# Decode attention: whole cached rows in three buffers, a signal for the first piece, later merge and gate loads, output weights split inside the prompt's units

## What was changed

1. Sequence d goes to buffer d mod 3; the third one (`ck2`, `nk2`) lies where the gate weights and the last columns of `yT6` are put later. Keys and values of a row come in one load. The load of d+3 is issued when the values of d have been used; sequence 0 is loaded in unit 22, 1 in unit 23, 2 after the last unit.
2. The half partitions of the third dilation group now take four neighbouring rows (`4*hi : 4*hi+4`) instead of every second one; the mask follows.
3. The second group's rows come first and have a semaphore of their own; the first two batches of key transposes wait for that alone, the third for the rest. The separate wait for values falls away.
4. The merge's first load moves from before the sequences to behind the load of sequence 4; gate rows 5 to 7 are loaded behind sequence 5 and rows 0 to 4 after the values of sequence 5 have been used, instead of one row per sequence. They are split in the order 5, 6, 7, 0 to 4, three and five instead of four and four.
5. The output weights come in three loads during units 1, 8 and 9. They are split in the long units 9, 11, 13 and 15, two rows in each, instead of beside the sequences.
6. The loop over sequences is unrolled.

```diff
-        WO5 = (1, PT, PT + 1, 2 * PT)
-        ROWS5 = {NSEQ - 4: (4, 5), NSEQ - 3: (6, 7)}
+        WO5 = {1: slice(0, 2), PT: slice(2, 4), PT + 1: slice(4, KT)}
+        ROWS5 = {PT + 1: 0, PT + 3: 2}
...
+        def cache_landed(d):
+            return (ck_landed[0], ck_landed[1], vp_landed[0])[d % 3], (0, 0, 96)[d % 3] + 16 * (d // 3 + 1)
+        def others_landed(d):
+            return (vp_landed[1], v_landed[0], v_landed[1])[d % 3], (256, 384, 384)[d % 3] + 96 * (d // 3 + 1)
...
-            def load_sequence(i, d, part):
-                cs = slice(part * KVH * HD, (part + 1) * KVH * HD)
-                sp.dma_start(ck[:, sl, 0, cs], c1[:, cs]).then_inc(landed[sl], 16)
-                sp.dma_start(ck[:, sl, 1:5, cs], c2.rearrange("(i r) n -> i r n", r=4)[:, :, cs]).then_inc(landed[sl], 16)
+            def load_sequence(d):
+                landed, rest = cache_landed(d)[0], others_landed(d)[0]
+                to, own = cached(d), newest(d)
+                sp.dma_start(to[:, 1:5, :], c2.rearrange("(i r) n -> i r n", r=4)).then_inc(landed, 16)
                 for hi in range(2):
-                    sp.dma_start(ck[64 * hi:64 * hi + 64, sl, 5:9, cs],
-                                 c3.rearrange("(i r) n -> i r n", r=16)[:, hi:8:2, cs]).then_inc(landed[sl], 16)
+                    sp.dma_start(to[64 * hi:64 * hi + 64, 5:9, :],
+                                 c3.rearrange("(i r) n -> i r n", r=16)[:, 4 * hi:4 * hi + 4, :]).then_inc(rest, 16)
+                sp.dma_start(to[:, 0, :], c1).then_inc(rest, 16)
...
             def sample(i, d):
-                sp.dma_start(wg6[:, one, :], wg_src[:, one, :]).then_inc(wg_landed[0], 16)
-                sp.wait_ge(f4["so_full"], turn_of(i, 2, d + 1))
-                if d < NSEQ - 2:
-                    load_sequence(i, d + 2, 1)
+                sp.wait_ge(f4["so_full"], d + 1)
+                if d + 3 < NSEQ:
+                    load_sequence(d + 3)
+                if d == 1:
+                    load_merge(sp, 0)
+                if d == 2:
+                    load_wide(slice(5, KT))
+                if d == NSEQ - 3:
+                    load_wide(slice(0, 5))
                 elif d == NSEQ - 2:
                     load_merge(sp, 1)
...
-                if d < NSEQ - 4:
-                    sp.wait_ge(f4["ktr_full"], turn_of(i, 14, 7 * (d + 3)))
-                    load_sequence(i, d + 4, 0)
...
@@ section4_scalar, body of a unit
+                    if un in ROWS5 and j in (0, 4):
+                        row = bass.ds(turn_of(i, 2, ROWS5[un] + j // 4), 1)
+                        for x, cs in halves():
+                            last = act.copy(wh5[x][:, row, :], wo5[:, row, cs])
@@ section4_vector, body of a unit (both taken out of sample)
+                    if un in ROWS5 and j in (2, 6):
+                        for x, cs in halves():
+                            last = dve.tensor_tensor(wl5[:, row, cs], wo5[:, row, cs], wh5[x][:, row, :].bitcast(F32), ALU.subtract)
...
@@ section4_tensor
             def turn_keys(i, d, batches):
                 if 0 in batches:
-                    pe.wait_ge(ck_landed[sl], turn_of(i, 112, 112 * (d // 2 + 1)))
+                    pe.wait_ge(*cache_landed(d))
                 for k in batches:
+                    if k == 2:
+                        pe.wait_ge(*others_landed(d))
```

More of the change, by code:

```diff
@@ L93, in shape_constants @@
     for a in range(4):
-        parts.append(np.where((2 * a + k // 64) == t, 0, NEG) + 0.0 * k)
+        parts.append(np.where((a + 4 * (k // 64)) == t, 0, NEG) + 0.0 * k)
     c["smask"] = np.concatenate([p + np.zeros((P, p.shape[1])) for p in parts], 1)
@@ L231, in trunk_kernel @@
         kn0 = placed("kn0", 146048, [P, KVH * HD])
+        ck2 = placed("ck2", 51200, [P, 9, 2 * KVH * HD])
+        nk2 = placed("nk2", 93696, [NGR * DSEQ, 2 * KVH * HD])
         gain = keep("gain", [P, D])
@@ L1125, in trunk_kernel @@
             full added low_ready""".split()}
+        WIDE = (5, 6, 7, 0, 1, 2, 3, 4)
         in5 = tile_landed
@@ L1218, in wide_high @@
         def wide_high(act, k):
-            act.wait_ge(wg_landed[0], X0 + 16 * (k + 1))
+            act.wait_ge(wg_landed[0], X0 + (16 if k > 4 else 32))
             act.activation(wgh6[:, k, :], wg6[:, k, :], ACT.Copy, scale=gk[:, LAST0, k:k + 1]).then_inc(wh_ready, 1)
         def wide_low(dve, k):
-            dve.wait_ge(wh_ready, W6 + k + 1)
+            dve.wait_ge(wh_ready, W6 + WIDE.index(k) + 1)
             dve.scalar_tensor_tensor(wgl6[:, k, :], wg6[:, k, :], gk[:, LAST0, k:k + 1], wgh6[:, k, :].bitcast(F32),
@@ L1497, in gates @@
                     if t == 0 and x == 0:
-                        pe.wait_ge(wl_ready, W6 + k + 1)
+                        pe.wait_ge(wl_ready, W6 + WIDE.index(k) + 1)
                     high, low = (h_tile(t)[:, y, k, :] for y in range(2))
@@ L1572, in sequences @@
         def sequences(eng, body):
[L1574 to L1577, removed]
+            for d in range(NSEQ):
                 body(None, d)
@@ L1592, in rows4, with cached, newest @@
             return x[bass.ds(res, 1), at:at + 64, :].rearrange("r p n -> (r p) n")
+        def cached(d):
+            return ck2[:, :, :] if d % 3 == 2 else ck[:, d % 3, :, :]
+        def newest(d):
+            return nk2[:, :] if d % 3 == 2 else nk[:, d % 3, :]
+        def cache_landed(d):
+            return (ck_landed[0], ck_landed[1], vp_landed[0])[d % 3], (0, 0, 96)[d % 3] + 16 * (d // 3 + 1)
+        def others_landed(d):
+            return (vp_landed[1], v_landed[0], v_landed[1])[d % 3], (256, 384, 384)[d % 3] + 96 * (d // 3 + 1)
         def first_rows(sp):
@@ L1628, in section4_sync @@
             caches = [a[f"cache_kv_g{g}"].rearrange("s t c h d -> s t (c h d)") for g in (1, 2, 3)]
-            def load_sequence(i, d, part):
-                sl, one = d % 2, bass.ds(turn_of(i, 2, d), 1)
-                landed = (ck_landed, vp_landed)[part]
-                cs = slice(part * KVH * HD, (part + 1) * KVH * HD)
-                c1, c2, c3 = (c[one].rearrange("s t n -> (s t) n") for c in caches)
-                sp.dma_start(ck[:, sl, 0, cs], c1[:, cs]).then_inc(landed[sl], 16)
-                sp.dma_start(ck[:, sl, 1:5, cs], c2.rearrange("(i r) n -> i r n", r=4)[:, :, cs]).then_inc(landed[sl], 16)
+            def load_sequence(d):
+                landed, rest = cache_landed(d)[0], others_landed(d)[0]
+                to, own = cached(d), newest(d)
+                c1, c2, c3 = (c[d] for c in caches)
+                sp.dma_start(to[:, 1:5, :], c2.rearrange("(i r) n -> i r n", r=4)).then_inc(landed, 16)
                 for hi in range(2):
-                    sp.dma_start(ck[64 * hi:64 * hi + 64, sl, 5:9, cs],
-                                 c3.rearrange("(i r) n -> i r n", r=16)[:, hi:8:2, cs]).then_inc(landed[sl], 16)
+                    sp.dma_start(to[64 * hi:64 * hi + 64, 5:9, :],
+                                 c3.rearrange("(i r) n -> i r n", r=16)[:, 4 * hi:4 * hi + 4, :]).then_inc(rest, 16)
+                sp.dma_start(to[:, 0, :], c1).then_inc(rest, 16)
                 for g in range(NGR):
-                    sp.dma_start(nk[g * DSEQ:(g + 1) * DSEQ, sl, cs],
-                                 s["kv"][bass.ds(turn_of(i, 2 * DSEQ, SEQ + d * DSEQ), DSEQ), part, g, :]).then_inc(landed[sl], 16)
+                    sp.dma_start(own[g * DSEQ:(g + 1) * DSEQ, :].rearrange("t (c n) -> t c n", c=2),
+                                 s["kv"][SEQ + d * DSEQ:SEQ + (d + 1) * DSEQ, :, g, :]).then_inc(rest, 16)
             def body(i, un, kind, before, nth):
@@ L1665, in body @@
                 if un in WO5:
-                    ks = slice(2 * WO5.index(un), 2 * WO5.index(un) + 2)
+                    ks = WO5[un]
                     sp.dma_start(wo5[:, ks, :], a["a_out_w"][0].rearrange("(k p) n -> p k n", p=P)[:, ks, :]).then_inc(w5_landed, 16)
                 if un >= UN - 2:
-                    load_sequence(None, un - (UN - 2), 0)
+                    load_sequence(un - (UN - 2))
                 if un > 1:
@@ L1682, in section4_sync, with load_wide @@
             store(None, UN - 2)
-            for d in range(2):
-                load_sequence(None, d, 1)
             store(None, UN - 1)
             wg_src = a["ple_gate_w"][1].rearrange("(k p) n -> p k n", p=P)
+            def load_wide(ks):
+                sp.dma_start(wg6[:, ks, :], wg_src[:, ks, :]).then_inc(wg_landed[0], 16)
             def sample(i, d):
-                one = bass.ds(turn_of(i, 2, d), 1)
-                sp.wait_ge(wg_landed[0], turn_of(i, 32, X0 + 16 * d))
-                alone(sp)
-                sp.dma_start(wg6[:, one, :], wg_src[:, one, :]).then_inc(wg_landed[0], 16)
-                sp.wait_ge(f4["so_full"], turn_of(i, 2, d + 1))
-                alone(sp)
-                if d < NSEQ - 2:
-                    load_sequence(i, d + 2, 1)
+                sp.wait_ge(f4["so_full"], d + 1)
+                if d + 3 < NSEQ:
```

(57 more changed lines are left out.)

## The program it belongs to

```
DILATION_GROUPS = ((128, 1), (512, 4), (2048, 16))      # cache rows kept per sequence: 128, 512, 1024
def dilated_attend(q, kv_groups, rows_groups):
    for gi in range(N_DGROUPS):
        window, dil = DILATION_GROUPS[gi]
        idx = rows_groups[gi][:, None] - dil * jnp.arange(window // dil + 1)[None, :]
        kg, vg = jnp.take(k, idx, axis=1), jnp.take(v, idx, axis=1)      # idx < 0 is masked
        s = jnp.einsum('bqkrd,bqjkd->bqkrj', qg, kg)
        lse = jax.nn.logsumexp(s, axis=-1)
        outs.append(jnp.einsum('bqkrj,bqjkd->bqkrd', jnp.exp(s - lse[..., None]), vg))
    wts = jax.nn.softmax(jnp.stack(lses, axis=0), axis=0)
    return jnp.sum(jnp.stack(outs, axis=0) * wts[..., None], axis=0)
# then: y = (o * silu(gate)) @ out_w ; h = h + y ; h = h + sigmoid(rms_norm(h) @ gate_w) * (p @ ple_w)
```

## Where the time went without the edit

| | |
|---|---|
| median of 3 runs | 2417.03 us (2416.79 to 2419.07) |
| profiled execution: its time, its span | 2422.38 us, 2420.5 us |
| granted TensorE clock, mean | 0.982 |
| PE, DVE, ACT busy | 95%, 59%, 45% |
| DMA over the span | 260.02 MB, 107 GB/s |
| new tokens' stage (first key transpose to first output product) | 2050.45 to 2161.11 us |

### Profiler output for the unedited kernel

How to read it: one execution, slowest core, us unless ns; L and a number is a source line. 1 busy time by engine, 2 the same in 40 slices (tenths; PEclk the granted TensorE clock), 3 DMA queues, 4 the chain that set the end, 5 groups by cost and what they waited for, 6 DMA issues and landing times. The chain is left out here.

```text
span 2420.5 us, 39793 instructions
## 1 busy us (share of the span) xinstructions
PE 2306.4 (95%) x13280; PEld 1926.6 (80%) x13280; DVE 1433.3 (59%) x3078; ACT 1083.0 (45%) x2438; POOL 451.3 (19%) x337
## 2 busy tenths in 40 slices
PE   6999999999999999999999999998999998779998
PEld 6987987987987778876888888887898887557775
DVE  5766666667666443334744887822666666577532
ACT  5555555456357322413323334323667777432221
POOL 2054054045045000000311343301000000001100
PEclk9999999999999999999999999998999999979999
DMA  4322422421414542311144232232344446983310
GB/s 123 102 75 72 130 72 66 129 71 67 138 53 153 206 156 105 125 35 35 67 172 137 85 117 84 76 106 84 74 103 105 94 120 163 238 244 119 120 53 22
DMA packets 190642, 260.02 MB, mean 107 GB/s; under 512 B 33832, under 2 KB 127168, under 8 KB 188441
## 3 DMA queue, kind: packets, MB, share of 16 engines
q1 hardware_dynamic: 190488, 258.01, 34.9%
HBM read 192.46 MB, written 69.29 MB: 108 GB/s over the span
## 5 line engine op out<-in xcount | busy, mean ns | idle before, releaser
L866 PE MATMUL bank<-wh,uH 128*128 128x512 f32 x704 | 274.4, 390 | 0.3 <-ACT sqr L953 0.3
L867 PE MATMUL bank<-wl,uH 128*128 128x512 f32 x704 | 274.0, 389 | 0.0
L868 PE MATMUL bank<-wh,uL 128*128 128x512 f32 x704 | 273.9, 389 | 0.0
L1806 ACT ACTIVATE sc<-sc,nmx 128x128 f32<-128x128 f32 (+1 forms) x384 | 169.7, 443 | 104.6 <-DVE nmx L1896 103.3
L2836 PE MATMUL bank<-uH,wxh 128*128 128x364 f32 (+1 forms) x504 | 166.4, 330 | 2.1 <-ACT raw L2455 1.3
L2043 PE MATMUL bank<-kT,qT 128*128 128x128 f32 (+1 forms) x768 | 163.5, 337 | 4.0 <-ACT qT L1772 4.0
L2837 PE MATMUL bank<-uL,wxh 128*128 128x364 f32 (+1 forms) x504 | 165.6, 329 | 0.0
L2838 PE MATMUL bank<-uH,wxl 128*128 128x364 f32 (+1 forms) x504 | 165.6, 329 | 0.0
L866 PEld LDWEIGHTS bank<-wh,uH 128*128 128x128 f32 x704 | 132.2, 188 | 27.8 <-issue 0.7
L868 PEld LDWEIGHTS bank<-wh,uL 128*128 128x128 f32 x704 | 132.2, 188 | 27.6
L867 PEld LDWEIGHTS bank<-wl,uH 128*128 128x128 f32 x704 | 132.2, 188 | 27.4
(11 more groups left out here) (397 smaller groups left out, 5522.8 us busy)
## 6 DMA issues: line engine op xcount, KB each, us to landing
mix<-scratch_acum SPq DMA_DIRECT2D x32, 512.0 KB, 3.8
yin<-scratch_yT SPq DMA_DIRECT2D x16, 1024.0 KB, 4.8
wr<-in_a_in_w SPq DMA_DIRECT2D x16, 1024.0 KB, 7.6
wx<-in_m_in_w SPq DMA_DIRECT2D x24, 512.0 KB, 4.0
scratch_q<-rot SPq DMA_DIRECT2D x48, 256.0 KB, 2.0
scratch_u<-ub SPq DMA_DIRECT2D x48, 256.0 KB, 2.9
u<-scratch_u SPq DMA_DIRECT2D x24, 512.0 KB, 5.0
qn<-scratch_q SPq DMA_DIRECT2D x46, 256.0 KB, 3.6
```

The costliest lines, as they stand in the source:

```text
L866: pe.matmul(bank[:, t % 3, :], high, whigh, start=(k == 0), stop=False)
L867: pe.matmul(bank[:, t % 3, :], high, wlow, start=False, stop=False)
L868: last = pe.matmul(bank[:, t % 3, :], low, whigh, start=False, stop=(k == KT - 1))
L1806: last = act.activation(v, v, ACT.Exp, bias=nmx[:, sl, head(j, x):head(j, x) + 1], accum_out=mxs[:, sl, AH + head(j, x):AH + head(j, x) + 1])
```

## Expected

The prediction took DMA to bound the stretch of the new tokens, with short pieces costing most of the bandwidth. 18 us recovered, less 3 for splits and 2 for late gate and merge loads, gave 13 us less: 2404 us, range 2396 to 2413.

## Measured

The kernel needs nearly the same time, 0.34% more.

The changed kernel takes 2425.44 us (median, 2421.2 to 2429.4) against 2418.35 us (2416.66 to 2419.07): a ratio of 1.0034, 95% interval 1.0021 to 1.0046. Its profiled execution took 2428.05 us, with a span of 2426.3 us.

A forecast was written before the change was run, and what follows sets the result against it.

The forecast's parts named there:

- 3 us lost for the splits: Long units: eight output-weight rows, each two VectorE passes of about 0.69 us, partly in VectorE's idle time; 3 us charged.
- 2 us for later gate and merge loads: After the sequences: late gate rows and the merge of tile 1 behind them cost about 2 us.
- I take 18 of the 27 us as recovered: New tokens: six steps take 86.7 us against 59.7; 18 us of the loss comes back, partly through the clock.
- The short pieces cost most of the bandwidth: New tokens' loads: 1 KB pieces hold the full DMA engines to 218 GB/s, against 248 where long rows are loaded.
- the 300 estimated: New tokens' loads: at 300 GB/s with longer pieces, a 2.36 MB sequence lands in 8 us, under a 9.95 us step.
- The free step of 10 us on TensorE: New tokens: a sequence that waits for nothing takes 9.95 us on TensorE.
- The rival for slower, 2432 us: New tokens' loads stay at 218 GB/s, nothing gained; later merge plus 11 us of splitting give about 2432 us; slower 0.05.

## Looking back

### Why the prediction was wrong

The forecast was 2404 us, 13 us less, as the sum of 18 us won among the new tokens, 3 us lost for the splits and 2 us for later gate and merge loads. The kernel became 7 us slower (2425.44 against 2418.35 us, ratio 1.0034).

**The main cause.** What made the kernel slower and not only less fast than hoped is the early load of sequences 0 and 1. They are now loaded whole, 2.36 MB each, inside the prompt's last two units, on the queue that also carries those units' stores and next keys. In the unit after the first such load VectorE stood 2.81 us for a store behind it, TensorE then ran at a clock of 0.50 for 6 us, and the unit took 16.95 us instead of 11.85. With only the keys of the two sequences loaded there the unit took 11.87 us and the kernel's ratio to before fell from 1.0034 to 1.0018, which is some 4 us, with intervals that overlap. With the stores issued ahead of the sequence the next unit's keys came behind it, the unit took 22.09 us and the ratio was 1.0061, with an interval above that of the changed kernel. The cost is not the same in each execution: in two other kernels with sequences loaded as early the unit took 13.72 and 16.40 us. The Trainium skill, on the page "DMA: Bandwidth & Descriptors", section "Queues, rings and completion order", says that each DMA engine takes the descriptors of a ring in order. The trace agrees: with the stores ahead, TensorE waited 8.3 us for loads of 64 KB of keys behind a sequence. The prediction looked for the cost of the early loads nowhere: that term was missing, 2 to 5 us.

**The step that failed most: "I take 18 of the 27 us as recovered".** 27 us is what the steps of the new tokens took beyond steps that wait for nothing. The stage of the new tokens, from the first key transpose to the output projection, won 5.6 us (110.7 to 105.1 us). The 27 us were put down to DMA bandwidth, but TensorE waited for loads of keys in only 10.0 of them; the rest were waits for ScalarE (one of 4.6 us) and VectorE (3.9 us in all), one for instructions (3.0 us), and time at the half clock. Three things show it:

- With the split of the output weights put back beside the sequences, all new loads kept, the stage was 110.3 us, as before. With that split alone moved in the kernel before, it was 99.7 us in the profile, and that kernel took 2417.81 us, where the whole change, with only the keys of sequences 0 and 1 loaded early, took 2419.68 us on the same chip. So the loads brought the stage nothing that shows; freeing VectorE and ScalarE did.
- "The short pieces cost most of the bandwidth" was wrong. In the stage's DMA records an engine moved 1 KB pieces at 13.1 bytes per ns before and 8 KB pieces at 17.0 after, 272 GB/s for 16 engines and not the 300 estimated. With rows loaded in halves again the stage was 1.2 us longer, and the last unit of the prompt, up to the first key transpose, 3.0 us.
- The waits that the loads gave up were partly replaced. After, three gaps of 10.3 us in all end 1.4 to 1.5 us behind a 16 KB load of instructions, against one of 3.0 us before; in the longest, 4.6 us, a load of keys landed only 0.36 us before TensorE went on, so that 5.7 us are left to the instructions alone. The kernel before with its loop unrolled and nothing else had 9.1 us of them, and with rows loaded in halves 7.6 us remained: they come with the unrolled program, not with long pieces. The Trainium skill, page "Runtime: NRT & Kernel Launch", section "Instruction fetch mechanics", calls the refill by 16 KiB mostly hidden and full unrolling preferable where possible. In this stage, with the DMA engines at a share of 0.8 to 1.0, it is not hidden.

**What was right.** The splits were charged 3 us and cost the units 3.9. The free step of 10 us on TensorE stayed. The later gate and merge loads were charged 2 us; from the output projection to the end the kernel took 0.4 us more, so they cost almost nothing there. The rival for slower, 2432 us, had nothing won among the new tokens, 11 us lost for the splits and the later merge in its way; the splits cost 3.9 us, and it did not have the early loads either.

**What stays open.** How much the stage won is known to a few microseconds only: the profiled execution of the kernel before was 4.0 us above the median of its runs. With the early loads mended the kernel is still 0.18% (0.07 to 0.29) slower than before. The instruction gaps are a candidate, but the unrolled kernel of before gave 1.0009 (0.9996 to 1.0021), which settles nothing, and three buffers under a loop were not tried. In the profiled execution 2.2 us arose ahead of all that the change touches; no run explains them.

### What to carry to other kernels

Before a large load is moved ahead on a shared queue, list what small transfers come behind it in that time and which engine waits for them: here 2.36 MB in front of a store or a key load cost 2 to 10 us. Count a stage's waits by their releaser before calling it bound by DMA: a full queue is not yet the wait that ends last. And unrolling a loop in a stage with busy DMA engines is a change of its own, with instruction loads to pay for.

### What the runs showed of the hardware

- A short idle time of TensorE can cost twice: after a gap of 2.55 us the granted clock was 0.50 for the next 6 us, although TensorE was busy for 5.91 of them. After a gap of 1.57 us at the same place in another kernel it stayed at 1.00.
- TensorE broke off for 1.6 to 5.0 us, mostly in the middle of a group of products, while 16 KB of instructions were loaded, and went on 1.3 to 1.6 us after that load had ended. In the stage of the new tokens such gaps came to 7.6 to 10.3 us in each of the six kernels with the loop unrolled, some of it at the same time as a wait for keys, and to 3.0 and 4.8 us in the two kernels with the loop.
- With mostly 1 KB pieces 252 GB/s were reached over a stage of 100 us; 8 KB pieces moved only about a third faster per engine than 1 KB pieces of before (17.0 against 13.1 bytes per ns).
